# Routing front and heavy experts of a mixture-of-experts layer: order of ranks, counts, flags and weights, and a semaphore of its own for the activation

## The edit

On TensorE: the sum of the third token tile's logits moves ahead of one of the products that nobody reads; the ranks of the third tile move ahead of the counts, with a semaphore for each; two of the unread products behind the counts go, and one comes in ahead of the loop; the flags are read behind the first gather and no longer behind the two turns. On VectorE: the flags come ahead of all three tiles' gate weights. In the loop, for heavy experts: the second block's bias stands between the main and the extra products of the first four slices of the up product, and the activation of the main block waits for the main product alone.

```diff
@@ SyncE, the loop
                 for m in range(KC // 2):
-                    sp.wait_ge(up_used, (i - 1) * KC + 2 * m + 2)
+                    sp.wait_ge(up_used, (i - 1) * (KC - 1) + min(2 * m + 2, KC - 1))
+                    if m == KC // 2 - 1:
+                        sp.wait_ge(main_up, i)
@@ VectorE
             ranks(1)
-            weigh_experts(0)
             dve.wait_ge(rank_done, 2)
             ranks(2)
...
             choose_rows(0)
 
+            dve.wait_ge(count_done, 1)
             V(v_.tensor_copy(cnt[0:1, :], bank(6)[0:1, 0:NE]))
...
             V(v_.tensor_copy(flag_i[0:1, :], flag_f[0:1, :]))
-            weigh_experts(1)
-            weigh_experts(2)
+            dve.sem_inc(route_ready, 1)
+            for tt in range(3):
+                weigh_experts(tt)
             dve.sem_inc(sc_added, 1)
-            dve.sem_inc(route_ready, 1)
+            dve.sem_inc(gates_ready, 1)
...
-                dve.wait_ge(up_used, i * KC + KC)
+                dve.wait_ge(main_up, i + 1)
                 swiglu(0)
                 with dve.If(now_b > 0):
+                    dve.wait_ge(up_used, i * (KC - 1) + KC - 1)
                     swiglu(1)
@@ TensorE, ahead of the loop
             router_parts(2)
+            router_sum(2)
             stay_awake(2)
-            router_sum(2)
             stay_awake(2)
...
             ranks(1, (0, 1)).then_inc(rank_done, 1)
+            ranks(2, (0, 1))
             stay_awake(1)
-            ranks(2, (0, 1))
...
+            pe.wait_ge(masks_ready, 2)
+            ranks(2, (2,)).then_inc(rank_done, 1)
             counts(0)
             counts(1)
-            pe.wait_ge(masks_ready, 2)
-            ranks(2, (2,))
-            counts(2).then_inc(rank_done, 1)
-            stay_awake(1)
-            stay_awake(1)
+            counts(2).then_inc(count_done, 1)
...
             gather(2, first=True)
-            pe.wait_ge(main_copied, 1)
-            turn_block(0).then_inc(main_turned, 1)
-            pe.wait_ge(xn_ready, 1)
-            turn_block(1).then_inc(gathered_turned_done, 1)
             pe.wait_ge(route_ready, 1)
             items = pe.value_load(flag_i[0:1, 0:1], min_val=NE, max_val=ITEMS)
             last_reg, now_reg = pe.alloc_register("last_b"), pe.alloc_register("now_b")
             pe.reg_mov(now_reg, pe.value_load(flag_i[0:1, 1:2], min_val=0, max_val=1))
             pe.reg_mov(last_reg, 0)
+            pe.wait_ge(main_copied, 1)
+            turn_block(0).then_inc(main_turned, 1)
+            pe.wait_ge(xn_ready, 1)
+            turn_block(1).then_inc(gathered_turned_done, 1)
+            pe.wait_ge(gates_ready, 1)
             turn_gates()
+            stay_awake(2)
             pe.wait_ge(extra_copied, 1)
@@ TensorE, the loop
                 def up(blocks):
                     if blocks == 2:
                         pe.wait_ge(y_ready, i + 1)
-                    for v in range(blocks):
-                        ins = up_bias(v)
-                    ins.then_inc(bup_used, 1)
+                    ins = up_bias(0)
+                    if blocks == 1:
+                        ins.then_inc(bup_used, 1)
                     for k4 in range(0, KC, 4):
                         for k in range(k4, k4 + 4):
                             if k % 2 == 0:
                                 pe.wait_ge(up_in[k // 2], i * 16 + 16)
                             ins = up_main(k)
-                            if blocks == 1:
+                            if k == KC - 1:
+                                ins.then_inc(main_up, 1)
+                            elif blocks == 1:
                                 ins.then_inc(up_used, 1)
                         if blocks == 2:
+                            if k4 == 0:
+                                up_bias(1).then_inc(bup_used, 1)
                             for k in range(k4, k4 + 4):
-                                up_extra(k).then_inc(up_used, 1)
+                                ins = up_extra(k)
+                                if k != KC - 2:
+                                    ins.then_inc(up_used, 1)
```

More of the change, by code:

```diff
@@ L300, in layer_kernel @@
         part_done, part_ready = sem("part_done"), sem("part_ready")
-        y_done, extra_copied = sem("y_done"), sem("extra_copied")
+        count_done, gates_ready = sem("count_done"), sem("gates_ready")
+        y_done, extra_copied, main_up = sem("y_done"), sem("extra_copied"), sem("main_up")
         main_done, main_copied, main_turned = map(sem, ("main_done", "main_copied", "main_turned"))
```

## The computation

```python
def moe(u, router_w, router_b, w_up, b_up, w_down, b_down):      # 320 tokens x 1024
    logits = (xf @ router_w + router_b).astype(jnp.float32)       # 32 experts
    top_val, top_idx = lax.top_k(logits, TOP_K)                   # 4 of 32
    gates = jax.nn.softmax(top_val, axis=-1)
    ...
    def expert_block(args):
        xblk, e = args
        hcat = xblk @ w_up[e] + b_up[e]                           # 1024 -> 2048
        x_glu, x_lin = hcat[:, :D_FF], hcat[:, D_FF:]
        x_glu = jnp.minimum(x_glu, SWIGLU_LIMIT)
        x_lin = jnp.clip(x_lin, -SWIGLU_LIMIT, SWIGLU_LIMIT)
        a = x_glu * jax.nn.sigmoid(SWIGLU_ALPHA * x_glu) * (x_lin + 1)
        return a @ w_down[e] + b_down[e]                          # 1024 -> 1024
```

## Baseline

| | |
|---|---|
| median of 3 runs | 1428.52 us |
| profiled execution, its time | 1427.44 us |
| profiled execution, its span | 1425.7 us |
| TensorE busy | 1378.7 us (97%) |
| VectorE busy | 519.8 us (36%) |
| ScalarE busy | 243.6 us (17%) |
| mean rate of HBM | 368 GB/s |
| mean granted TensorE clock | 0.991 |
| chain that ended last | TensorE 81%, DMA 11%, issue 4% |

### Its profile

The page is one execution under the profiler, slowest core; times in us unless marked ns, Lnnn a source line. Parts: engine busy times, 40 slices in busy tenths (PEclk is TensorE's granted clock), DMA queues, the critical chain, the costliest instruction groups (busy, mean ns, idle before and its releaser), DMA issues.

```text
span 1425.7 us, 22438 instructions
## 1 busy us (share of the span) xinstructions
PE 1378.7 (97%) x7953; PEld 578.8 (41%) x7954; DVE 519.8 (36%) x1162; ACT 243.6 (17%) x435; POOL 24.4 (2%) x45
## 2 busy tenths in 40 slices
PE   5999999999999999999999999999999999999996
PEld 2655666665443333333333333333333333333332
DVE  2211356554683232333233332323332332323325
ACT  0001334443021111111111111111111111111111
POOL 0000000000030000000000000000000000000000
PEclk9999999999999999999999999999999999999998
DMA  9949548999939899999999999999999999998981
GB/s 357 370 183 349 201 162 319 415 425 384 349 138 359 359 421 414 425 427 423 425 426 427 427 372 372 414 425 426 427 424 425 428 426 427 423 425 325 419 345 37
DMA packets 62917, 524.78 MB, mean 368 GB/s; under 512 B 8732, under 2 KB 10325, under 8 KB 22762
## 3 DMA queue, kind: packets, MB, share of 16 engines
q1 hardware_dynamic: 58896, 517.61, 88.5%
q0 software_dynamic: 2160, 5.96, 1.2%
q10 hardware_dynamic: 1834, 0.84, 0.3%
HBM read 520.92 MB, written 3.46 MB: 368 GB/s over the span
## 4 chain that ended last, share of the span: by engine, by line
PE 81%; DMA 11%; issue 4%; DVE 2%; SPq 1%; ACT 0%; ACTq 0%; DVEq 0%; POOLq 0%
PE ps L1882 29%; PE ps L1962 14%; PE ps L1373 6%; DMA arena<-in_w_up 6%; PE ps L1820 5%; DMA arena<-in_cache_v 4%; PE ps L1436 3%; PE ps L1774 3%; PE ps L1664 3%; PE ps L1874 2%; PE ps L1606 2%; PE ps L1433 2%; PE ps L1778 2%; PE ps L1892 2%; DMA arena<-by_distance 1%
## 5 line engine op out<-in xcount | busy, mean ns | idle before, releaser
L1882 PE MATMUL ps<-arena 128*64 128x512 f32 x2048 | 453.0, 599 | 3.3 <-DMA arena<-in_w_up 3.3
L1882 PEld LDWEIGHTS ps<-arena 128*64 128x64 f32 x2048 | 144.6, 138 | 309.3 <-issue 300.9
L1962 PE MATMUL ps<-arena 128*64 128x512 f32 x1024 | 226.8, 595 | 0.1
L1373 PE MATMUL ps<-arena 128*128 128x128 f32 (+4 forms) x1071 | 149.6, 280 | 19.9 <-DVE arena L793 11.2
L1293 DVE TENSOR_SCALAR arena<-ps 128x512 f32<-128x512 f32 (+1 forms) x35 | 24.2, 691 | 369.9 <-PE ps L1882 308.3
L1373 PEld LDWEIGHTS ps<-arena 128*128 128x128 f32 (+4 forms) x1071 | 114.7, 142 | 84.1 <-issue 48.9
L1962 PEld LDWEIGHTS ps<-arena 128*64 128x64 f32 x1024 | 70.9, 137 | 150.1 <-issue 150.1
L736 ACT ACTIVATE arena<-arena 128x512 f32<-128x512 f32 (+1 forms) x35 | 22.1, 632 | 445.0 <-DVE arena L1293 445.0
L1228 DVE TENSOR_TENSOR arena<-arena,ps 128x512 f32<-128x512 f32 x32 | 22.1, 690 | 192.6 <-PE ps L1811 192.6
L1436 PE MATMUL ps<-arena 128*128 128x320 f32 x288 | 83.0, 440 | 1.8 <-DVE arena L821 1.8
L1820 PE MATMUL ps<-arena 64*128 64x512 f32 x288 | 79.7, 637 | 0.0
(11 more groups left out here) (271 smaller groups left out, 981.2 us busy)
## 6 DMA issues: line engine op xcount, KB each, us to landing
arena<-in_w_up SPq DMA_DIRECT2D x128, 2048.0 KB, 15.8
arena<-in_w_down SPq DMA_DIRECT2D x128, 1024.0 KB, 13.8
arena<-in_w_ada SPq DMA_DIRECT2D x12, 2048.0 KB, 17.5
arena<-in_cache_k SPq DMA_DIRECT2D x16, 1536.0 KB, 14.3
arena<-in_cache_v SPq DMA_DIRECT2D x16, 1536.0 KB, 9.5
arena<-in_w_in SPq DMA_DIRECT2D x6, 2048.0 KB, 21.9
arena<-in_cache_k SPq DMA_DIRECT2D x32, 192.0 KB, 12.8
arena<-in_cache_v SPq DMA_DIRECT2D x32, 192.0 KB, 10.7
```

The costliest lines, as they stand in the source:

```text
L1373: return nc.tensor.transpose(o, i, ident[0:n, 0:n])
L1882: ins = mm(bank(part)[64 * h:64 * h + 64], xe_t[:, 0, at:at + 64], up_w[:, k, FF * part + 512 * h:FF * part + 512 * h + 512], start=False, ...
L1962: ins = mm(bank(3)[64 * h:64 * h + 64], a_t[:, 0, at:at + 64], dn_w[:, kk, 512 * h:512 * h + 512], start=kk == 0, stop=kk == KC - 1)
```

## Measured

The changed kernel takes 1422.16 us (median of 9 runs, 1419.05 to 1424.7); the kernel before, on the same chip, 1428.37 us (median of 9, 1425.93 to 1430.8).

The account below looks back on a forecast made before the run. The prediction took TensorE, busy 97% of the span, to bound the kernel; 1.0 us ahead of the loop plus 1.0 us in heavy experts made 2.0 us, from 1428.5 to 1426.5 us, range 1424.5 to 1428.8 us.

Parts of the forecast that it names:

- The second bias only moves within TensorE's work: Up product of heavy experts in the loop: moving the second block's bias only reorders TensorE's work; no gain or loss counted.
- the premise that the change is worth only the idle time of TensorE that it closes: Whole kernel: TensorE is busy 97% of the span, so gains come only from its idle time closed, in two places.
- takes some of that back: Ahead of the loop: the new unread product, 0.99 us, offsets part of the flags' gain where it outlasts the needed copies.
- Ahead of the loop 1.0 us were forecast: Before the expert loop: gather about 0.7 us earlier, plus net 0.3 us from reading flags behind the gather.
- the unread products' tail: Ahead of the first gather: unread products run until 411.94 us, past the choice of rows at 411.48; removal gains 0.4 us.
- The flags' idle time: Behind the two turns: TensorE idles 1.27 us for reading flags; perhaps half hidden behind the gather, net 0.3 us.
- the wait of 0.51 us would go: Heavy experts: activation starts one group of extra products earlier, freeing ScalarE in time; three such waits, 1.5 us in all.
- One of these gains would vanish into the waits for up weights: Late in the loop: loads set the pace in three waits, 3.3 us; one heavy-expert gain probably vanishes, leaving 1.0 us.
- The rival: Ahead of the gather: TensorE idles, clock falls, some 4 us of work at half speed, 1432.5 us; slower by over 0.2%: 0.05.

## Review

### Why the prediction was wrong

It forecast 1426.5 us, 2.0 us faster; the kernel became about 6.4 us faster (ratio 0.9955, interval 0.9942 to 0.9969).

**The main cause.** The largest single part of the gain is TensorE's granted clock, which the prediction priced nowhere on the side of before. A turn is one pass of the expert loop, a heavy turn one whose expert has extra rows (turns 2, 14 and 29). In the profiled execution before, the clock fell to 0.5 (1.2 GHz in place of 2.4) three times: behind the bias products at the loop's start, and in the first two heavy turns behind two groups of one-row bias products in a row. Each fall cost 1.7 us, 5.1 us together. The touched stretches became 10.75 us shorter in all (1.41 ahead of the loop, 3.00 in turn 1, 6.34 in the heavy turns), and 3.5 us came back in the light ones. The cause is shown for the heavy turns: with the second bias moved between the main and the extra products of the first four slices and nothing else changed, the heavy turns went from 44.3, 44.3 and 42.6 us to 42.6 each and the kernel from 1427.64 to 1424.21 us (ratio 0.9970, against 0.9955 for the whole change); over four kernels with the biases together the clock fell in 9 of 12 heavy turns, over four with them apart in none of 12. This accounts for 3.4 of the 5.1 us; that the change also removes the fall at the loop's start is not shown. The Trainium skill says in "TensorE: Matmul & The Clock Gate", section "What's actually happening", that the clock is throttled by default, at 1.2 GHz, and that activity releases it; the level of the falls, 0.50, agrees. In turn 2 of the kernel before TensorE was busy 2.00 of 2.00 us ahead of the fall. The Trainium skill ties falls, in "TensorE: Matmul & The Clock Gate", section "HAM oscillation — how this bites in real kernels", to gaps in which TensorE idles; this fall came without such a gap. That the single row of weights of these products is the reason is argued from this and from the move, and not shown by itself.

**Point by point.**

- "The second bias only moves within TensorE's work", priced at nothing: this is the step that failed, and with it the premise that the change is worth only the idle time of TensorE that it closes. The products and their lengths are the same, as it said, but what the clock does behind them is not. The rows that it rested on do not show this, nor does the page, whose clock line has a 9 in every slice but the last: a loss of 1.7 us is a twentieth of a slice of 35.6 us. It takes windows of a few microseconds.
- The unread product ahead of the loop "takes some of that back": it took nothing. Without it TensorE waits 1.02 us for VectorE's copy instead and the loop starts at the same point (14.94 us against 14.97 behind the third tile's turning), and the clock then fell. With it the clock at the loop's start held in 3 of 3 kernels, without it in 2 of 5. That it prevents the fall is likely, not shown, since two kernels held without it.
- Ahead of the loop 1.0 us were forecast: 1.41 measured, with the mechanism as told but its parts mis-sized. The gather came 1.07 us earlier (0.7 forecast): 0.8 from the earlier choice of rows (0.3 forecast) and 0.3 from the unread products' tail (0.4 forecast). The flags' idle time went from 1.27 to 0.29 us, but only 0.34 us of that reached the loop (0.3 forecast), since TensorE next needs VectorE's copy of the turned rows, which now starts 5.20 us behind the gather in place of 4.86; the unread product fills that wait.
- In a heavy turn the wait of 0.51 us would go: right in mechanism, too small. With the activation's own semaphore alone a heavy turn went from 42.6 to 41.6 us where the clock is set aside, 1.0 us; the row names only the 0.51 us of the wait for the gathered copy, and the rest is time between and behind the transposes that no wait's row counts.
- One of these gains would vanish into the waits for up weights: right in kind, too small. The light turns grew by 3.5 us in the changed kernel and by 2.0 with the loop's two edits alone, but by 0.1 with the bias moved alone and 0.2 with the front's edits alone. All five kernels with the early activation gave back time there (0.7 to 3.5 us). So of the 2.9 us that the semaphore alone closes, a quarter (0.7) came back, and of the 6.3 us that the loop's edits close, a third (2.0). Adding the semaphore to the bias move did not change the ratio (0.9970 for both), within intervals too wide to show 1 us.
- The rival, a fall of the clock because two unread products go: it did not happen; TensorE idled 0.69 us ahead of the gather with the clock at 1.00. It was the right quantity at the wrong place and with the wrong sign. It was also priced too high, at 4 us where a fall of this trace costs 1.7, and its 1432.5 us left out the forecast gain of 2.0.

The ratios agree with this: the edits ahead of the loop alone (1425.32 us) gave 0.0015 and the loop's edits alone (1422.64 us) 0.0030, which add up to the 0.0045 of the whole. The intervals of the ratios (each 0.0010 to 0.0018 to either side) are too wide to rank the single edits: the semaphore alone (1426.53 us, 0.9976, interval 0.9958 to 0.9993) is not told apart from the bias move (0.9970, interval 0.9954 to 0.9986) by them. That the clock has its part rests on the traces and on the mean granted clock over all executions: 0.9894 before and 0.9928 with the bias moved, 0.9892 with the semaphore alone.

**What stays open.** Turn 1 before was 1.3 us longer than after beyond the fall, most of it (0.94 us) idle time of TensorE inside the gather with no releaser named; in the same way it was 2.7 us longer in the changed kernel without the unread product, 1.7 with the semaphore alone, 0.6 with the loop's edits alone, and no longer in the other four. Whether the change removes this or chance does is not settled. Nor is it settled why one heavy turn falls and another, with the same instructions, does not.

### What to carry to other kernels

Before pricing a reordering of TensorE's work, cut the trace into windows of a few microseconds and read the granted clock: two groups of products with one row of weights, one behind the other, were followed by a loss of 1.7 us or more in 9 of 12 heavy turns though the engine was busy throughout, and neither the waits nor the slices of the page show it. Put such products between long ones. Where loads and products are nearly balanced, ask of each saved microsecond whether the loads can follow it: here 2.0 of the 6.3 us that the loop's edits closed came back as waits for weights.

### What the runs showed of the hardware

- The granted clock fell with TensorE busy 100% of the time, and each fall in the loop cost the same 1.7 us; only the one in the changed kernel with its biases together again cost twice that (3.4 us, 44.99 us for the turn in place of 41.64).
- The same instructions fell in one turn and not in another, and untouched code ahead of the experts differed in its clock between profiled executions (0.97 in the changed kernel's and 1.00 in before's from 200 to 250 us); the changed kernel's lost 2.84 us there against before's. A single pair of profiled executions can hide nearly half of such a gain.
- With loads of 12.6 MB a turn (8.4 MB and 4.2 MB of weights in float32) at some 426 GB/s (kernel before, 1100 to 1260 us), a turn bound by loads took 30.3 us against 28.8 bound by TensorE.
